# Head norms: sums of squares with a head's squares stationary, and roots with tokens on partitions

## The edit

The sum over a head's channels is turned over: the head's squares are the stationary operand, 128 tokens at a time, and one column of ones moves, so a head's sums stand in one column with tokens on partitions. Two matmuls per head take the place of one. The roots are taken on a tile of 128 x 2n (n heads) in place of 16x256, in three tiles of their own. The spread takes a head's column, broadcast along the row, as stationary operand and the 128x128 identity as moving one, again two matmuls per head. `zsel` and its fills go; the other users of `spread` keep it.

```diff
+        hn_v = sb("hn_v", [P, 4 * H], F32, room(128))
+        hn_y = sb("hn_y", [P, 4 * H], F32, room(128))
+        hn_r = sb("hn_r", [P, 4 * H], F32, room(128))
...
+        HN_HEADS = {"l2": 2 * H, "gdn": H, "moba": H}
...
-            act_chain.link(act, nc.scalar.activation(st_y[0:16, :], st_v[0:16, :], ACT.Ln))
-            nc.scalar.activation(st_y[0:16, :], st_y[0:16, :], ACT.Exp, scale=-0.5).then_inc(hn_root, 1)
-
-        def headnorm_pe(pe, name, n, sq, rows):
+            m = TT * HN_HEADS[name]
+            act_chain.link(act, nc.scalar.activation(hn_y[:, 0:m], hn_v[:, 0:m], ACT.Ln))
+            nc.scalar.activation(hn_y[:, 0:m], hn_y[:, 0:m], ACT.Exp, scale=-0.5).then_inc(hn_root, 1)
+
+        def headnorm_pe(pe, name, sq):
+            n = HN_HEADS[name]
             k, s0 = HN_AT[name], HN_SQ[name]
             for h in range(n):
                 if h % 8 == 0:
                     pe.wait_ge(hn_sq, s0 + h // 8 + 1)
-                last = nc.tensor.matmul(ps[0:16, 7, 0:T], zsel[:, 15 - h:31 - h], sq(h // 8)[:, h % 8, :],
-                                        start=(h == 0), stop=(h == n - 1))
+                for c in range(TT):
+                    last = nc.tensor.matmul(ps[:, 7, c * n + h:c * n + h + 1], sq(h // 8)[:, h % 8, c * P:(c + 1) * P],
+                                            ones[:, 0:1], start=True, stop=True)
...
                 for hh in range(2):
-                    last = spread(4 + hp % 4, hh, rows, 2 * hp + hh)
+                    for c in range(TT):
+                        at = c * n + 2 * hp + hh
+                        last = nc.tensor.matmul(ps[:, 4 + hp % 4, hh * T + c * P:hh * T + (c + 1) * P],
+                                                hn_r[:, at:at + 1].to_broadcast([P, P]), ident[:], start=True, stop=True)
...
-            v, y = st_v[0:16, :], st_y[0:16, :]
-            nc.vector.tensor_scalar(v, ps[0:16, 7, 0:T], scale, EPS, ALU.mult, ALU.add).then_inc(hn_var, 1)
+            nc.vector.tensor_scalar(hn_v[:, 0:m], ps[:, 7, 0:m], scale, EPS, ALU.mult, ALU.add).then_inc(hn_var, 1)
             yield
             dve.wait_ge(hn_root, k + 1)
-            newton(dve, v, y, rows).then_inc(hn_done, 1)
+            newton(dve, hn_v[:, 0:m], hn_y[:, 0:m], hn_r[:, 0:m]).then_inc(hn_done, 1)
...
-            pool.memset(zsel[:], 0.0).then_inc(start_p, 1)
-            pool.wait_ge(start_p, 2)
-            pool.memset(zsel[:, 15:16], 1.0).then_inc(start_p, 1)
...
-            pe.wait_ge(start_p, 3)
+            pe.wait_ge(start_p, 1)
```

More of the change, by code:

```diff
@@ L1385, in spread, with headnorm_dve @@
                                     rows, start=True, stop=True)
-        def headnorm_dve(dve, name, src, n, scale, rows, extra=None):
-            k = HN_AT[name]
+        def headnorm_dve(dve, name, src, scale, extra=None):
+            k, n = HN_AT[name], HN_HEADS[name]
+            m = TT * n
             dve.wait_ge(hn_rows, k + 1)
-            v, y = st_v[0:16, :], st_y[0:16, :]
-            nc.vector.tensor_scalar(v, ps[0:16, 7, 0:T], scale, EPS, ALU.mult, ALU.add).then_inc(hn_var, 1)
+            nc.vector.tensor_scalar(hn_v[:, 0:m], ps[:, 7, 0:m], scale, EPS, ALU.mult, ALU.add).then_inc(hn_var, 1)
             yield
             dve.wait_ge(hn_root, k + 1)
-            newton(dve, v, y, rows).then_inc(hn_done, 1)
+            newton(dve, hn_v[:, 0:m], hn_y[:, 0:m], hn_r[:, 0:m]).then_inc(hn_done, 1)
             yield
@@ L1555, in build @@
         row_b, row_g = ar[0:16, RBETA, :], ar[0:16, RG, :]
-        rows_hn = ar[0:16, RQK, :]
         g_nat = small[:, :, 16:32]
@@ L1613, in mixer_dve @@
             e0 = G["mix2b"].e0
-            l2 = headnorm_dve(dve, "l2", l2_src, 16, 1.0, rows_hn, extra=P ** -0.5)
+            l2 = headnorm_dve(dve, "l2", l2_src, 1.0, extra=P ** -0.5)
             taps = gconv_taps(dve, 5)
@@ L1734, in mixer_dve @@
             yield
-            yield from headnorm_dve(dve, "gdn", og_src, H, 1 / P, rows_hn)
+            yield from headnorm_dve(dve, "gdn", og_src, 1 / P)
             dve.wait_ge(rel_back, 16 * 2 * H)
@@ L1890, in mixer_pe @@
             e0 = G["mix2b"].e0
-            l2 = headnorm_pe(pe, "l2", 16, l2_sq, rows_hn)
+            l2 = headnorm_pe(pe, "l2", l2_sq)
             pe.wait_ge(evicted, e0)
@@ L2035, in mixer_pe @@
             gs.wait(pe, "o")
-            gdn = headnorm_pe(pe, "gdn", H, gdn_sq, rows_hn)
+            gdn = headnorm_pe(pe, "gdn", gdn_sq)
             next(gdn)
@@ L2142, in build @@
         mem_in, out_done, start_v, start_p = sem("mem_in"), sem("out_done"), sem("start_v"), sem("start_p")
-        zsel = sb("zsel", [P, 32], F32, room(128))
         applied, ln_out, x_added, out_ready = sem("applied"), sem("ln_out"), sem("x_added"), sem("out_ready")
@@ L2355, in _ @@
             prep_dve(dve, "gdn", og_src, lambda c: col("gdn_norm"), None, 0, 4)
-            hn = headnorm_dve(dve, "moba", moba_src, H, 1 / P, rows_hn)
+            hn = headnorm_dve(dve, "moba", moba_src, 1 / P)
             next(hn)
@@ L2404, in _ @@
             multiply(pe, G["qkv_a"], "mix2")
-            hn = headnorm_pe(pe, "moba", H, moba_sq, rows_hn)
+            hn = headnorm_pe(pe, "moba", moba_sq)
             multiply(pe, G["mix2b"], filler=mixer_pe(pe, hn))
```

## The computation

```python
def l2norm(x):                       # q_a, k_a: 8 heads each
    return x * rsqrt(sum(x * x, -1) + EPS)

def rmsnorm_2(x, g):                 # o_a and o_b: 8 heads each, 128 channels
    return x * rsqrt(mean(x * x, -1) + EPS) * g

q_a, k_a = l2norm(q_a), l2norm(k_a)
o_a = rmsnorm_2(gated_delta_rule(q_a, k_a, v_a, g, beta), gdn_norm_g) * silu(z_a)
o_b = rmsnorm_2(moba_attention(q_b, k_b, v_b, rel_bias), moba_norm_g)
x = x + concat([o_a, o_b]) @ w_out
```

## The kernel as it stood

| | before |
|---|---|
| time, median of 3 runs | 2670.63 us (2669.84 to 2671.37) |
| the profiled execution's own time, and its span | 2675.11 us, 2673.3 us |
| TensorE matmuls busy | 2542.0 us (95%), 14646 |
| TensorE weight loads busy | 2211.6 us (83%) |
| VectorE, ScalarE busy | 1659.5 us (62%), 1274.7 us (48%) |
| mean granted TensorE clock | 0.973 of full speed |
| chain that ended last, by engine | TensorE 89%, VectorE 6%, ScalarE 2%, issue 1%, DMA 1% |

### Profiler output for the unedited kernel

One profiled execution on the slowest core, in us unless ns is written; L12 is line 12 of the kernel. 1 busy time (PEld: TensorE's weight loads), 2 busy tenths in 40 slices (PEclk: granted clock), 3 DMA queues, 4 the chain that ended last, 5 costly groups with the idle time before them and its releaser, 6 DMA issues.

```text
span 2673.3 us, 37323 instructions
## 1 busy us (share of the span) xinstructions
PE 2542.0 (95%) x14646; PEld 2211.6 (83%) x14646; DVE 1659.5 (62%) x2164; ACT 1274.7 (48%) x1633; POOL 62.2 (2%) x56
## 2 busy tenths in 40 slices
PE   6998788999999999997999999999899999999997
PEld 5887477888888888886889989887788888888886
DVE  5799565556565654446776436756676767675454
ACT  4446455544444444445453444745554444444342
POOL 0000000000000000000002210000000000000000
PEclk9999789999999999998999999999899999999998
DMA  6554044455555555653553234554355555555553
GB/s 203 174 157 127 0 131 139 160 189 189 187 189 188 188 190 170 205 182 103 196 166 124 84 119 142 177 186 158 111 189 188 188 188 188 188 188 189 178 188 122
DMA packets 235791, 436.23 MB, mean 163 GB/s; under 512 B 14232, under 2 KB 32680, under 8 KB 235552
## 3 DMA queue, kind: packets, MB, share of 16 engines
q1 hardware_dynamic: 232368, 424.02, 49.2%
q0 software_dynamic: 2160, 6.44, 0.8%
q10 hardware_dynamic: 1152, 4.19, 0.4%
HBM read 432.51 MB, written 3.69 MB: 163 GB/s over the span
## 4 chain that ended last, share of the span: by engine, by line
PE 89%; DVE 6%; ACT 2%; issue 1%; DMA 1%; DVEq 0%; SPq 0%; ACTq 0%
PE ps L745 49%; PE ps L748 24%; DVE w_lo L430 2%; PE ps L754 2%; PE ps L756 2%; PE ps L757 2%; DVE ar L1141 1%; PE ps L1165 1%; PE ps L1384 1%; PE ps L1991 1%; PE ps L1997 1%; DMA w_raw<-in_w_in 1%; PE ps L731 1%; PE ps L734 1%; PE ps L733 1%
## 5 line engine op out<-in xcount | busy, mean ns | idle before, releaser
L430 DVE TENSOR_TENSOR w_lo<-w_raw,w_hi 128x1024 fp32r<-128x1024 f32 (+3 forms) x820 | 993.5, 1217 | 794.5 <-ACT w_hi L424 792.7
L745 PE MATMUL ps<-x,w_hi 128*128 128x512 f32 x4320 | 1374.6, 400 | 62.1 <-DVE x L885 28.5
L424 ACT ACTIVATE w_hi<-w_raw 128x1024 fp32r<-128x1024 f32 (+3 forms) x820 | 852.4, 1045 | 945.2 <-PE ps L748 860.1
L748 PEld LDWEIGHTS ps<-x,w_lo 128*128 128x128 f32 x4320 | 820.0, 190 | 195.1
L748 PE MATMUL ps<-x,w_lo 128*128 128x256 f32 x4320 | 855.3, 280 | 0.0
L745 PEld LDWEIGHTS ps<-x,w_hi 128*128 128x128 f32 x4320 | 666.8, 191 | 67.2 <-issue 51.5
L745 PE MATMUL ps<-h,w_hi 128*128 128x512 f32 x1408 | 444.2, 397 | 4.5 <-DVE w_lo L430 4.5
L748 PEld LDWEIGHTS ps<-h,w_lo 128*128 128x128 f32 x1408 | 265.3, 188 | 62.8
L748 PE MATMUL ps<-h,w_lo 128*128 128x256 f32 x1408 | 277.2, 278 | 0.0
L745 PEld LDWEIGHTS ps<-h,w_hi 128*128 128x128 f32 x1408 | 215.1, 189 | 5.2 <-DVE w_lo L430 5.1
L466 ACT ACTIVATE half<-ps 128x512 f32<-128x512 f32 x170 | 99.6, 592 | 103.0 <-PE ps L748 102.8
(11 more groups left out here) (303 smaller groups left out, 1749.8 us busy)
## 6 DMA issues: line engine op xcount, KB each, us to landing
w_raw<-in_w_gate SPq DMA_DIRECT2D x88, 1024.0 KB, 5.2
w_raw<-in_w_up SPq DMA_DIRECT2D x88, 1024.0 KB, 5.2
w_raw<-in_w_down SPq DMA_DIRECT2D x88, 1024.0 KB, 5.1
w_raw<-in_w_in SPq DMA_DIRECT2D x80, 1024.0 KB, 5.1
w_raw<-in_w_out SPq DMA_DIRECT2D x32, 1024.0 KB, 5.1
w_raw<-in_w_xkv SPq DMA_DIRECT2D x8, 1024.0 KB, 5.0
w_raw<-in_w_uq SPq DMA_DIRECT2D x18, 256.0 KB, 3.8
w_raw<-in_w_ukv SPq DMA_DIRECT2D x16, 256.0 KB, 4.0
```

Of the source, the lines that this page charges most:

```text
L424: nc.scalar.activation(w_hi[:, u % HIS, 0:ks.stop - ks.start, cs], w_raw[:, slot(g, j), ks, cs], ACT.Copy)\
L430: nc.vector.tensor_tensor(w_lo[:, slot(g, j), ks, cs], w_raw[:, slot(g, j), ks, cs], w_hi[:, u % HIS, 0:ks.stop - ks.start, cs].bitcast(F3 ...
L745: nc.tensor.matmul(bank, w_h(k, cs), x(k).rearrange("p a n -> p (a n)"), start=(n == 0 and k == 0), stop=False)
L748: ins = nc.tensor.matmul(bank[:, T:2 * T], w_l(k, cs), x(k)[:, 0, :], start=False, stop=(final and k == ks.stop - 1))
```

## Expected

The prediction took TensorE to bound the kernel, with its clock the larger term. Sums -0.7, spreads -0.3, moba spreads -3 and clock falls +5.4 gave about +1.5 us: 2672 us, range 2667 to 2678.

## Timing with the edit

Change in run time: +0.28%.

| | before | after |
|---|---|---|
| time, median of 6 runs | 2670.24 us (2666.34 to 2675.57) | 2679.46 us (2676.15 to 2682.39) |
| ratio to before, 95% interval | | 1.0028 (1.0015 to 1.0040) |
| the profiled execution's own time, and its span | 2675.11 us, 2673.3 us | 2676.15 us, 2674.0 us |
| TensorE matmuls, weight loads busy | 2542.0 us, 2211.6 us | 2541.0 us, 2225.0 us |
| VectorE, ScalarE busy | 1659.5 us, 1274.7 us | 1656.8 us, 1273.0 us |

The change made the kernel slower by about 0.3%. The two profiled executions hardly differ in time: that of before was among its slowest, that of after the fastest of its six. Sums over the whole span therefore say little here, and the stretches around the three norms are read instead.

What follows compares the result with a forecast made beforehand.

Steps and rivals of the forecast that it cites:

- TensorE's own time bounds these stretches: All three norms: TensorE's time counts, through squares and spreads between weight products; shorter roots on VectorE and ScalarE mostly do not.
- Sums, 0.7 us saved by the loads' rate: Head sums: 128 loads at about 0.105 us each, 13.5 us in all against 14.2, so 0.7 us saved.
- Spreads, nothing to 0.5 us saved: Four heads' spread: 16 loads at 0.113 us, 1.8 us against 1.92; nothing to 0.5 us saved in all.
- The moba spreads give back 3 us: Moba spreads and products behind: the lowered clock costs some 1 and 2 us, which full-array spreads should give back.
- The clock falls at three of the four sums, 1.8 us each, 5.4 us: Behind the one-column sums: clock falls to half after about three of four stretches, costing 1.8 us each, 5.4 us.
- Sum, +1.5 us forecast: Whole kernel: -0.7 - 0.3 - 3 + 5.4, about +1.5 us, for 2672 us.
- The strongest way to slower: Head sums: if loads cannot run under one-column matmuls, 0.2 us a pair, 128 pairs cost 12 us more, near 2684 us.
- The rival, that the sums cost by their loads: Sums issued twice: one column costs 13.9 us more, without extra half-clock time; 128 columns as slow within 2 us.

## Review

### Why the prediction was right on the direction and too small

The main cause of the slowdown is TensorE's clock. With one column moving, 32 weight loads in a row keep TensorE busy without a gap, and still the granted clock falls from 1.00 to 0.50 (2.4 to 1.2 GHz) in or just behind all four stretches of sums; the weight products behind them, which bound the kernel, then run at half speed for some microseconds. With 128 columns of ones moving in the same sums, and otherwise only the places of the sums in PSUM changed, the clock stayed at 1.00 and the kernel took 2668.35 us, a ratio of 0.9984 (0.9975 to 0.9993) to the kernel before, where one column gave 1.0028 (1.0015 to 1.0040) and, measured again, 1.0036 (1.0023 to 1.0050).

- **TensorE's own time bounds these stretches: right for l2 and gdn, not wholly for moba.** TensorE was busy throughout the first two, and the shorter roots on VectorE and ScalarE (2.7 and 1.7 us less busy time) bought nothing that shows. Behind the moba spreads, though, TensorE waits 0.8 us for a low part `w_lo` that VectorE makes behind its work on the heads, in every trace with the sums turned over and in none of the three of the kernel before. From the first spread to the start of that `w_lo` it is 8.8 us in both (1691.11 to 1699.88 us in one trace of before, 1693.63 to 1702.42 with 128 columns moving): the faster TensorE only gets there sooner.
- **Sums, 0.7 us saved by the loads' rate: wrong in its source, small.** A load went every 0.112 us, not 0.105, so eight heads take 3.58 us at full clock from the first load to that of the product behind, about as long as before (3.56). With 128 columns moving they take 3.57 to 3.58: at full clock the one column saves nothing. Both kinds of pair have the same load, so the load is what seems to set the pace.
- **Spreads, nothing to 0.5 us saved: too small.** Four heads' spread takes 1.78 us in place of 1.92, as forecast (1.8). For the six groups outside moba those 0.12 us already made 0.7, more than the sum allowed. Besides, a group of matmuls over 16 partitions or 16 columns started about 0.2 us late behind a product, and that goes as well (shown in the last section). With 128 columns moving the l2 stretch fell from 40.6 to 38.93 us and gdn from 25.74 to 24.92, at a clock of 1.00 in both kernels: 2.5 us.
- **The moba spreads give back 3 us: right in kind, a bit large.** The clock is 1.00 there now. With 128 columns moving in the sums, the moba stretch took 24.74 us against 27.31, 25.70 and 27.32 in three traces of the kernel before: 1.0 to 2.6 us, the shorter matmuls included, with the wait of 0.8 us for `w_lo` against it.
- **The clock falls at three of the four sums, 1.8 us each, 5.4 us: the step that failed, by its size.** It fell at all four, and longer: from the windows' granted clock, twice (1 - clock) times their length, the two traces have about 20 and 24 us at half clock around the sums, so 5 to 6 us per fall. I had charged a fall with about 3.5 us at half clock, which cost half of that. The three norms took 97.96 and 99.53 us in two traces with one column and 88.59 with 128 columns, so the falls cost 9.4 to 10.9 us, twice the forecast.
- **Sum, +1.5 us forecast.** The traces give -4.5 us without the falls (88.59 against 93.1, the mean of three traces of before) and +10.2 us by them: +5.6 us. The ratios say 2670 x 0.0028 = 7.5 and 9.6 us, and the median of 2679.46 lies just above the range that I gave (2667 to 2678). I had given 0.71 to a time within 0.2% of before and 0.20 to a slower one; measured are 0.28%, with an interval of 0.15 to 0.40, so the less likely outcome came, if barely.
- **The rest of 2 to 4 us** is the clock's too, as far as the record tells, but outside the norms. One minus the mean granted clock of an execution, times its span, is an estimate of the time that half clock took from it: 66.5 us in the mean of 16 executions of the kernel before (clock 0.973 to 0.978, on record to 0.001, which is 2.7 us of one execution), 77 and 81 in the two sets of the changed kernel (0.969 to 0.973), 64.4 with 128 columns moving (0.975 to 0.978). That is 11 to 14 us lost by the clock and 3 to 4 saved without it. Around the norms the traces show 7 to 9 of the 11 to 14. The other 3 to 5 fall where both kernels run the same matmuls; there, from the first matmul to the last, eight traces took 2536 to 2545 us, in no order by kernel, and why the clock should lose more there was not found.
- **The strongest way to slower, loads that cannot run under one-column matmuls, 0.2 us a pair and 12 us more: did not come.** The pairs went every 0.112 us at full clock. The kernel still became slower by more than 0.2%, by the other way, the clock.

The rival, that the sums cost by their loads, was tried once more with every sum issued twice. With 128 columns moving the kernel took 2683.87 us and the norms 14.3 us more than with single sums, which is 128 pairs at 0.112; with one column it took 2706.17 us, 22 us longer, although each matmul moves one column in place of 128.

The Trainium skill, "TensorE: Matmul & The Clock Gate", Part 1 (the HAM clock gate), says that the clock's gate follows how busy TensorE has been, and names idle gaps as what brings the half clock. The traces agree on the two levels, 0.50 and 1.00, but not that it takes an idle gap: here the profile shows 4.10 us busy of 4.10, and the clock fell. The same page of the Trainium skill, section LDWEIGHTS (loading the stationary operand), says that a load's time goes by its columns alone and gives columns / 1.2 in ns, 107 for 128. The traces have 112 per pair with a full load, which agrees nearly; four loads of a transpose, 128 columns from 16 partitions, took 0.32 us in all in the kernel before, with starts 0.06 us apart, which does not.

### What to carry to other kernels

Cutting the moving side of a matmul to one column saved no time here, where every matmul has its own load of 128 columns (0.112 us a pair with 1 or 128 columns moving), and in or behind 32 such matmul instructions in a row (3.6 us) the clock fell to half for some microseconds, which the products behind them paid for. If the stationary operand must be changed for every matmul, try a full 128 moving columns: here they cost nothing, the clock stayed at 1.00, and that was worth 11 to 13.6 us of 2680 (2679.46 and 2681.92 against 2668.35). Where the granted clock is below 1.00, compare the stretches from the same instruction to the same instruction across traces, and look at more than one trace of each kernel: whole spans differed by 7.3 us between two traces of the changed kernel (2674.0 and 2681.3 us) and by 8.6 us between two of the kernel before (2673.3 and 2664.7).

### What the runs showed of the hardware that was not expected

- The busy share does not tell a stretch that loses the clock: 4.10 of 4.10 us with a fall in it (one column moving in the sums ahead of it), 3.60 of 3.60 without one (128 columns).
- It is not a matter of one-column matmuls alone: in the kernel before, the clock fell around 16 matmul instructions in a row from 16 partitions (256 columns moving), in all three traces, while 8 of them in a row, and 16 in a row from 128 partitions onto 16 columns, ran at 1.00 in l2 and gdn. Why these differ was not tried.
- Matmuls with a small stationary operand cost time at both of their ends. Weight loads around four heads' spread, in the kernel before (16 partitions):

```profile
1396.44 0.19 PEld L757 LDWEIGHTS ps<-x,w_lo 128*128 128x128 f32 x1
1396.77 1.59 PEld L1384 LDWEIGHTS ps<-ar,ident_s 16*128 16x128 f32 x8
1398.69 0.19 PEld L754 LDWEIGHTS ps<-x,w_hi 128*128 128x128 f32 x1 [0.33 <-issue]
```

and in the kernel with 128 columns moving in the sums (spread over 128 partitions):

```profile
1397.83 0.19 PEld L760 LDWEIGHTS ps<-x,w_lo 128*128 128x128 f32 x1
1397.95 1.87 PEld L1387 LDWEIGHTS ps<-ident_s,hn_r 128*128 128x128 f32 x16
1399.74 0.19 PEld L757 LDWEIGHTS ps<-x,w_hi 128*128 128x128 f32 x1
```

In the kernel before, the spread's first load starts 0.33 us behind the last load of the products, over 128 partitions 0.12 us. From the first load of the spread to the first of the products behind it is 1.92 us before and 1.79 over 128 partitions; before there are 0.33 us without a load ahead of the product's first, where over 128 partitions it comes without a gap. Per round of spread and products l2 went from 4.99 us (1396.84 to 1401.83 at the starts of two spreads) to 4.66 (1398.22 to 1402.88): of the 0.33 us, 0.2 lie ahead of the spread and 0.13 between its first load and the product's. Loads of 128 partitions and 128 columns followed the products without such a gap in the kernel before too (L1927 at 1450.65 us, 0.12 us after the product's load).
